# Where two layers of a transformer meet: the first weight cast behind the second block's norm, and the first block's squares all on ScalarE

## The chip, the cores and the metric

One core of a Trainium2 chip runs the whole program. The metric is the time of one execution on the device in microseconds (us), lower is better. Three runs of the kernel before gave 1561.30 to 1562.22 us, with a median of 1561.85 us.

## The reference

Six stages work on one sequence of 256 tokens with 1024 channels (the fifth also on a context of 256 tokens), all in float32:

```python
# stages: even, ffn0, fox, ffn1, even2, odd2
g = norm_gains[l]
h = rms_norm(x, g[0])
mix = mixer(h)                        # projections, a mixer, an out projection
x = x + rms_norm(mix, g[1])
h = rms_norm(x, g[2])
x = x + rms_norm(conv_ffn(h, ...), g[3])
...
h = rms_norm(x, g_pre) * (1 + scale) + shift     # before even2 and odd2
```

Between the out projection of one stage and the first projection of the next stands a short serial piece: the norm of the projection's output, the residual sum into `x`, the norm of the new `x`, and its turn into the layout that the next projection wants. This document calls it a meeting. The change is made there.

## The kernel before

**Projections.** TensorE multiplies float32 matrices as three products of split values: a high part (rounded to float32r) and a low part (the rest) of the activations, and the same of the weights. The weights come as a stream of chunks of 8 tiles of 128x128 (512 KB) into four buffers `RAWB`. ScalarE casts each chunk into `WH` (line 314, `cast_to(c)` casts all chunks up to number c), VectorE subtracts and writes `WL` (line 331, `rest_to(c)` likewise). `WH` and `WL` have three buffers each. The DMA queue asks for chunk c once chunk c-4 has its `WL`, and a matmul waits for both parts of its chunk. The first projection of a stage uses chunk `m.opens(k)` ("the first chunk" below), and it is used up in one projection of 8 x 3 matmuls; the next needs `m.opens(k) + 1` ("the second chunk").

**A meeting.** The 256 tokens are two blocks of 128 (`first`, `second`), each with two halves of 512 channels. Every engine has one queue, written out by hand, and works it off in order:

- ScalarE, `seam_act`: squares of the out projection's output (`put_out`, kind "o", line 432), squares of the new `x` (`taken_in`, kind "p", line 432), the root of each norm by Ln and Exp (`root_act`, lines 475 and 477), the first chunks' casts, then eight high parts of the turned `x` (`high_act`, line 547).
- VectorE, `seam_dve`: gain and residual (lines 500 and 508), the squares of the second half of the new `x` (`squares_dve`, line 442), `mean_dve` (line 465), a correction step of each root (`root_dve`, lines 489 to 494), a diagonal matrix with the root (`diagonal_dve`, line 525), `WL` of the first chunk, eight low parts (`low_dve`, line 559), `WL` of the second chunk, and copies of modulation rows (`mod_row_dve`, line 902).
- TensorE, `seam_pe`: matmuls of a modulation matrix (line 877), which fill the time, around the turns of the two blocks (`turn_pe`, line 535: 16 matmuls each, with `x` against the diagonal matrix). The turned values stand in four PSUM banks, two channel tiles in each.

The high and low parts are made in the order `TURNS = [0, 2, 4, 6, 1, 3, 5, 7]`, two tiles of one bank far from each other. A bank is given back by the low part of its odd tile:

```python
    if j % 2:
        k.ps.free(dve, s, "turned", q, i)
```

and the projection that follows takes a bank before its first matmul, then waits tile by tile, in the order `TURNS`, for high and low parts (`project`, lines 364 to 366).

`seams(k)` lists the meetings. Five run through the changed lines: the start of the program ("even", with no stage before it), and the ways into "ffn0", "fox", "ffn1" and "even2". The last of these has a shift (`m.shift`), and makes its parts with other functions; it casts its second chunk among the high parts already. The way into "odd2" has code of its own, which the change leaves alone.

Of the kernel before, what the change touches and what calls it, by code (L numbers as in the profile page):

```python
# [306 lines left out]
def cast_to(k, act, c):  # L307

    while k.cast <= min(c, len(k.ws.split) - 1):
        i = k.cast  # L310
        if k.ws.split[i]:
            act.wait_ge(k.s_w[i % RAW], 16 * (i // RAW + 1))
            act.wait_ge(*k.PE.at("weights", before(k, i)))
            act.e.copy(k.WH[:, i % SPL, :], k.RAWB[:, i % RAW, :]).then_inc(*act.done("wh", i))  # L314
        k.cast += 1
# [29 lines left out]
def before(k, i):  # L345

    return max((x for x in range(i % SPL, i - SPL + 1, SPL) if k.ws.split[x]), default=None)
# [70 lines left out]
def stat(k, s, kind, tb):  # L418


    a = 5 * (((STAGES.index(s) % 2) * 2 + "op".index(kind)) * 4 + tb)
    return [k.NS[:, a + i:a + i + 1] for i in range(5)]


def half(h):
    return slice(512 * h, 512 * h + 512)


def squares_act(k, act, s, kind, tb, h, src):

    junk = k.junk.take(act, s, kind, tb, h)
    act.e.activation(junk, src, ACT.Square, scale=1.0 / 32, accum_out=stat(k, s, kind, tb)[h]).then_inc(
        *act.done(s, kind, tb, "ss", h))
    k.junk.free(act, s, kind, tb, h)


def squares_dve(k, dve, s, tb):

    x = k.X[:, tb, half(1)]
    junk = k.gained.take(dve, s, "p", tb)  # L440
    dve.wait_ge(*dve.last())
    dve.e.tensor_tensor_reduce(junk, x, x, 1.0, 1024 * EPS, ALU.mult, ALU.add, stat(k, s, "p", tb)[1]).then_inc(
        *dve.done(s, "p", tb, "ss", 1))
    k.gained.free(dve, s, "p", tb)


def squared_by_dve(s, kind, tb):

    return kind == "p" and (tb == 3 if s == "odd2" else s in SEAM_BANKS and tb < 2)


def mean_parts(k, s, kind, tb):

    c0, c1, v, r, w = stat(k, s, kind, tb)
    if squared_by_dve(s, kind, tb):
        return c0, c1, 1.0 / 1024, k.ACT.at(s, kind, tb, "ss", 0), k.DVE.at(s, kind, tb, "ss", 1)
    return v, c1, 1.0, k.DVE.at(s, kind, tb, "v"), k.ACT.at(s, kind, tb, "ss", 1)
# [10 lines left out]
def root_act(k, act, s, kind, tb):  # L468

    first, second, scale, first_in, second_in = mean_parts(k, s, kind, tb)  # L470
    r = stat(k, s, kind, tb)[3]
    act.wait_ge(k.s_cs, 16)
    act.wait_ge(*first_in)
    act.wait_ge(*second_in)
    act.e.activation(r, second, ACT.Ln, bias=first, scale=scale).then_inc(*act.done())
    act.wait_ge(*act.last())
    act.e.activation(r, r, ACT.Exp, bias=k.c_half, scale=-0.5).then_inc(*act.done(s, kind, tb, "r0"))
# [19 lines left out]
def gained_dve(k, dve, s, tb, h, src, gain):  # L497

    t = k.gained.take(dve, s, tb, h)
    dve.e.scalar_tensor_tensor(t, src, NEG_ROOT2, gain, ALU.mult, ALU.mult).then_inc(*dve.done(s, "gained", tb, h))  # L500
# [12 lines left out]
def x_ready(k, eng, prev, tb, h):  # L513

    if prev is None:
        eng.wait_ge(k.s_x[tb], 16)
    else:
        eng.wait_ge(*k.DVE.at(prev, "x", tb, h))
# [20 lines left out]
def high_act(k, act, s, q, j, hi, gain, shift=None):  # L539

    i, c = j // 2, 256 * (j % 2)
    if shift is None:
        act.wait_ge(k.s_ng, 16)
        act.wait_ge(*k.PE.at(s, "turned", q, i, 1))
        if j % 2:
            act.wait_ge(*k.DVE.at(s, "hl", q, j - 1))
        act.e.activation(hi, k.ps.of(s, "turned", q, i)[:, c:c + 256], ACT.Identity, scale=gain).then_inc(
            *act.done(s, "hh", q, j))
    else:
        act.wait_ge(*k.DVE.at(s, "shifted", q, j))  # L550
        act.e.activation(hi, k.whole(s, q).of(s, q, j), ACT.Copy).then_inc(*act.done(s, "hh", q, j))
# [31 lines left out]
def high_shifted_act(k, act, s, q, j, hi, gain, shift):  # L583


    i, c = j // 2, 256 * (j % 2)
    act.wait_ge(*k.PE.at(s, "turned", q, i, 1))
    if j % 2:
        act.wait_ge(*k.DVE.at(s, "hl", q, j - 1))
    act.e.activation(hi, k.ps.of(s, "turned", q, i)[:, c:c + 256], ACT.Identity, bias=shift, scale=gain).then_inc(  # L590
        *act.done(s, "hh", q, j))
    x = k.over.take(act, s, q, j)
    act.wait_ge(*act.last())
    act.e.activation(x, hi.bitcast(F32), ACT.Identity, bias=shift, scale=-1.0).then_inc(*act.done(s, "over", q, j))
# [28 lines left out]
SEAM_BANKS = {"ffn0": (0, 1), "fox": (2, 3), "ffn1": (4,), "even2": (5,)}  # L623
# [24 lines left out]
def seam_act(k, act, m):  # L648
    first, second = 2 * m.q, 2 * m.q + 1

    def put_out(tb, h):
        act.wait_ge(*k.PE.at(m.s, "out", tb, h))
        squares_act(k, act, m.s, "o", tb, h, k.ps.of(m.s, "out", tb, h))

    def taken_in(tb, h):
        x_ready(k, act, m.s, tb, h)
        squares_act(k, act, m.t, "p", tb, h, k.X[:, tb, half(h)])

    if m.s:
        put_out(first, 0)  # L660
        put_out(first, 1)
        root_act(k, act, m.s, "o", first)
        put_out(second, 0)
        if m.t:
            taken_in(first, 0)
            root_act(k, act, m.t, "p", first)
        put_out(second, 1)
        root_act(k, act, m.s, "o", second)
        if m.t:
            cast_to(k, act, m.opens(k))  # L670
            taken_in(second, 0)
            root_act(k, act, m.t, "p", second)
    else:
        for tb in (first, second):
            taken_in(tb, 0)
            taken_in(tb, 1)
            root_act(k, act, m.t, "p", tb)
    if m.t:
        cast_to(k, act, m.opens(k) + (not m.shift))
        for n, j in enumerate(TURNS):  # L680
            if m.shift and n % 2 == 0:
                high_shifted_act(k, act, m.t, m.q, j, m.high(j), m.gain(j), m.shift(j))
            else:
                high_act(k, act, m.t, m.q, j, m.high(j), m.gain(j), m.shift and m.shift(j))
            if n == 3:
                cast_to(k, act, m.opens(k) + 1)


def seam_dve(k, dve, m, gain=0, rows=None):
    first, second = 2 * m.q, 2 * m.q + 1  # L690

    def gained(tb, h):
        dve.wait_ge(*k.ACT.at(m.s, "o", tb, "ss", h))
        gained_dve(k, dve, m.s, tb, h, k.ps.of(m.s, "out", tb, h), rows[h] if rows else k.T[4 + h][:, :])
        k.ps.free(dve, m.s, "out", tb, h)

    if m.s:
        dve.wait_ge(k.s_gain, 32 * gain)
        mean_dve(k, dve, m.s, "o", first)
        gained(first, 0)  # L700
        gained(first, 1)
        root_dve(k, dve, m.s, "o", first)
        residual_dve(k, dve, m.s, first, 0)
        residual_dve(k, dve, m.s, first, 1)
        if m.t:
            squares_dve(k, dve, m.t, first)
        mean_dve(k, dve, m.s, "o", second)
        if m.t:
            mean_dve(k, dve, m.t, "p", first)
        gained(second, 0)  # L710
        if m.t:
            root_dve(k, dve, m.t, "p", first)
            diagonal_dve(k, dve, m.t, first, m.diag[0])
        gained(second, 1)
        root_dve(k, dve, m.s, "o", second)
        residual_dve(k, dve, m.s, second, 0)
        residual_dve(k, dve, m.s, second, 1)
        if m.t:
            squares_dve(k, dve, m.t, second)
    elif m.t:  # L720
        mean_dve(k, dve, m.t, "p", first)
        root_dve(k, dve, m.t, "p", first)
        diagonal_dve(k, dve, m.t, first, m.diag[0])
    if m.t:
        mean_dve(k, dve, m.t, "p", second)
        root_dve(k, dve, m.t, "p", second)
        diagonal_dve(k, dve, m.t, second, m.diag[1])
        rest_to(k, dve, m.opens(k))
        for n, j in enumerate(TURNS):
            if m.shift and n % 2:  # L730
                i = TURNS[n - 1]
                whole_dve(k, dve, m.t, m.q, j, m.gain(j), m.shift(j))
                low_shifted_dve(k, dve, m.t, m.q, i, m.low(i), m.gain(i))
            elif not m.shift:
                low_dve(k, dve, m.t, m.q, j, m.high(j), m.low(j), m.gain(j))
            if n == (3 if m.shift else 7):
                rest_to(k, dve, m.opens(k) + 1)
        for b in SEAM_BANKS[m.t] if m.s else ():
            mod_row_dve(k, dve, b)
# [2942 lines left out]
```

## Time and profile before

| | |
|---|---|
| median of the runs | 1561.85 us |
| the profiled execution | 1562.59 us |
| its span on the core | 1560.8 us |
| TensorE matmuls busy | 1520.0 us, 97% |
| VectorE busy | 1050.2 us, 67% |
| ScalarE busy | 835.2 us, 54% |
| mean granted TensorE clock | 0.997 |

The profiled execution has 1.8 us outside its span. Timelines give the start and length of each instruction or group of equal instructions, and in brackets the idle time of the engine ahead of it with what ended that wait. The four meetings with a stage before them lie at about 118 to 134, 319 to 335, 452 to 471 and 683 to 702 us; the start lies at 0 to 18 us.

### The profile page before, as it was taken

What the parts mean: (1) busy time and instruction counts of PE and PEld (TensorE: products, weight loads), DVE (VectorE), ACT (ScalarE), POOL (GpSimd) and SP (SyncE); (2) the same over time, 40 slices, a digit from 0 to 9 for tenths busy, and PEclk for the clock granted to TensorE, in tenths of its full rate; (3) what the DMA queues carried; (4) which work ended last, traced back from release to release, by engine and by line L of the source; (5) the groups of instructions that cost most, each with busy time, mean ns of one, the idle gap of its engine ahead of it and who ended that gap; (6) DMA issues with size and microseconds to landing.
All of it is one profiled execution on the core that took longest, in us unless ns stands there. A gap on an engine that the chain in (4) does not pass through costs nothing.

```text
span 1560.8 us, 23320 instructions
## 1 busy us (share of the span) xinstructions
PE 1520.0 (97%) x9044; PEld 1310.9 (84%) x9044; DVE 1050.2 (67%) x1928; ACT 835.2 (54%) x1518; POOL 197.5 (13%) x190
## 2 busy tenths in 40 slices
PE   7999999999999999999999999999998999999998
PEld 7988999979879888878888888787888888888887
DVE  6687777786768777875666567623646865555664
ACT  6876555565666546563333356634336264646564
POOL 0110111110000234412212000000003010000010
PEclk9999999999999999999999999999999999999999
DMA  7566666565346544653221211134322334333343
GB/s 263 163 235 224 224 221 206 187 209 192 114 159 228 184 154 158 201 163 103 84 70 54 81 53 44 53 95 130 100 95 95 122 112 132 117 121 121 102 136 121
DMA packets 64210, 219.54 MB, mean 141 GB/s; under 512 B 8155, under 2 KB 10459, under 8 KB 63973
## 3 DMA queue, kind: packets, MB, share of 16 engines
q1 hardware_dynamic: 60784, 214.27, 41.3%
q10 hardware_dynamic: 3316, 3.79, 0.8%
q8 instruction: 72, 1.18, 0.3%
q14 instruction: 38, 0.30, 0.1%
HBM read 216.93 MB, written 1.06 MB: 140 GB/s over the span
## 4 chain that ended last, share of the span: by engine, by line
PE 78%; DVE 11%; ACT 7%; issue 2%; DMA 1%; POOL 1%; SPq 0%; DVEq 0%; ACTq 0%; POOLq 0%
PE PS L364 22%; PE PS L366 22%; PE PS L365 22%; DVE WL L331 4%; PE PS L2986 3%; ACT WH L314 2%; PE PS L535 1%; PE PS L2323 1%; PE PS L2300 1%; PE PS L2255 1%; DVE AR L1619 1%; PE PS L3016 1%; PE PS L2310 1%; ACT AR L1814 1%; POOL AR L2114 1%
## 5 line engine op out<-in xcount | busy, mean ns | idle before, releaser
L331 DVE TENSOR_TENSOR WL<-RAWB,WH 128x1024 fp32r<-128x1024 f32 x345 | 432.2, 1256 | 220.3 <-ACT WH L314 214.5
L364 PE MATMUL PS<-RH,WH 128*128 128x256 f32 (+1 forms) x1560 | 497.2, 319 | 8.3 <-DVE RH L559 3.0
L366 PE MATMUL PS<-RH,WL 128*128 128x256 f32 (+1 forms) x1560 | 489.7, 314 | 0.0
L365 PE MATMUL PS<-RH,WH 128*128 128x256 f32 (+1 forms) x1560 | 489.6, 314 | 0.0
L314 ACT CAST WH<-RAWB 128x1024 fp32r<-128x1024 f32 x346 | 359.5, 1042 | 190.0 <-PE PS L366 177.5
L364 PEld LDWEIGHTS PS<-RH,WH 128*128 128x128 f32 x1560 | 297.7, 191 | 32.8 <-issue 5.5
L365 PEld LDWEIGHTS PS<-RH,WH 128*128 128x128 f32 x1560 | 297.9, 191 | 18.1 <-issue 0.2
L366 PEld LDWEIGHTS PS<-RH,WL 128*128 128x128 f32 x1560 | 297.6, 191 | 18.0
L364 PE MATMUL PS<-WH,RH 128*128 128x512 f32 (+1 forms) x768 | 303.5, 395 | 3.5 <-DVE WL L331 1.2
L365 PE MATMUL PS<-WL,RH 128*128 128x512 f32 (+1 forms) x768 | 296.1, 386 | 0.0
L366 PE MATMUL PS<-WH,RH 128*128 128x512 f32 (+1 forms) x768 | 295.9, 385 | 0.0
L364 PEld LDWEIGHTS PS<-WH,RH 128*128 128x128 f32 x768 | 144.6, 188 | 39.0 <-issue 5.5
L366 PEld LDWEIGHTS PS<-WH,RH 128*128 128x128 f32 x768 | 144.3, 188 | 29.5
L365 PEld LDWEIGHTS PS<-WL,RH 128*128 128x128 f32 x768 | 144.5, 188 | 28.5 <-issue 1.9
L1619 DVE SCALAR_TENSOR_TENSOR AR<-PS,PR,AR 128x255 f32<-128x255 f32 (+1 forms) x176 | 84.6, 481 | 48.6 <-ACT AR L1543 45.2
L1543 ACT ACTIVATE AR<-PS,PR 128x256 f32<-128x256 f32 x88 | 49.5, 563 | 110.0 <-PE PS L366 109.9
L1670 POOL TENSOR_TENSOR AR<-AR 128x256 f32<-128x256 f32 x44 | 57.0, 1298 | 276.0 <-ACT AR L1561 276.0
L3384 POOL TENSOR_TENSOR AR<-AR 128x512 f32<-128x512 f32 x16 | 21.5, 1346 | 290.0 <-ACT AR L3103 290.0
L2986 PE MATMUL PS<-AR 128*128 128x257 f32 x224 | 50.4, 379 | 0.0
L535 PEld LDWEIGHTS PS<-AR,X 128*128 128x128 f32 x256 | 32.4, 205 | 20.1 <-DVE NS L465 9.5
L535 PE MATMUL PS<-AR,X 128*128 128x128 f32 x256 | 34.9, 294 | 13.8 <-DVE NS L465 9.0
L2986 PEld LDWEIGHTS PS<-AR 128*128 128x128 f32 x224 | 42.3, 189 | 6.5
(384 smaller groups left out, 1608.1 us busy)
## 6 DMA issues: line engine op xcount, KB each, us to landing
RAWB<-ws SPq DMA_DIRECT2D x370, 512.0 KB, 3.5
AR<-ws SPq DMA_DIRECT2D x20, 512.0 KB, 4.9
X<-ws SPq DMA_DIRECT2D x4, 512.0 KB, 5.4
TMP<-gains SPq DMA_DIRECT2D x8, 256.0 KB, 4.7
AR<-stabilizers ACTq DMA_DIRECT2D x16, 128.0 KB, 3.0
CS<-cs SPq DMA_DIRECT2D x1, 1216.0 KB, 7.2
X<-x SPq DMA_DIRECT2D x2, 512.0 KB, 4.1
AR<-dec ACTq DMA_DIRECT2D x2, 512.0 KB, 5.8
```

Of the source, the lines that this page charges most:

```text
L314: act.e.copy(k.WH[:, i % SPL, :], k.RAWB[:, i % RAW, :]).then_inc(*act.done("wh", i))
L331: eng.e.tensor_tensor(k.WL[:, i % SPL, :], k.RAWB[:, i % RAW, :], k.WH[:, i % SPL, :].bitcast(F32), ALU.subtract).then_inc(*eng.done("wl", i))
L364: pe.e.matmul(o, wh, xh, start=first, stop=False)
L365: pe.e.matmul(o, wh, xl, start=False, stop=False)
L366: return pe.e.matmul(o, wl, xh, start=False, stop=last)
L535: t = pe.e.matmul(b[:, 256 * j + 128 * n:256 * j + 128 * n + 128], k.X[:, 2 * q + n, c:c + 128], dg, start=True, stop=True)
L1543: act_(g, k.ps.of(s, "up", m)[:, 0:256], ACT.Identity, bias=k.P("fcb", l * 44 + m), scale=k.P("fcw", (l * 3 + 2) * 44 + m)).then_inc(*act. ...
L1619: v.scalar_tensor_tensor(g[:, d:256], b[:, 0:256 - d], k.P("fcw", (l * 3 + 2 - d) * 44 + m), g[:, d:256], ALU.mult, ALU.add).then_inc(*dve ...
L1670: pool.e.tensor_tensor(L.GV.of(s, j), L.GV.of(s, j), L.GV.of(s, j + 22), ALU.mult).then_inc(*pool.done(s, "gated", j))
L1814: act_(x[:, 0:end], x[:, 0:end], ACT.Exp, bias=nm, scale=-1.0, accum_out=su).then_inc(*act.done(s, "exp", h, qb))
L2986: mm = pe.e.matmul(b, L.WW[d][:, n, 128 * qb:128 * qb + 128], L.value(h, n), start=n == 2, stop=n == blocks_seen[-1])
L3384: pool.e.tensor_tensor(W[:, 2:4, :], W[:, 2:4, :], L.ST[h % 2][:, 2:4, :], ALU.mult).then_inc(*pool.done(s, "wc", h, p - 1))
```

## The change

In `seam_act` the cast of the first chunk moves from between the root of the second block's output norm and the squares of the second block's new `x` to behind the root of these squares. Where the meeting has no shift, the cast of the second chunk moves from ahead of the eight high parts to behind the fourth of them. The squares of both halves of the first block's new `x` are ScalarE's; before, the second half was VectorE's. In `seam_dve` the `WL` of the second chunk moves, in meetings without a shift, from behind the eighth low part to behind the sixth.

```diff
 def squared_by_dve(s, kind, tb):
 
-    return kind == "p" and (tb == 3 if s == "odd2" else s in SEAM_BANKS and tb < 2)
+    return kind == "p" and (tb == 3 if s == "odd2" else s in SEAM_BANKS and tb == 1)
...
         if m.t:
             taken_in(first, 0)
+            taken_in(first, 1)
             root_act(k, act, m.t, "p", first)
         put_out(second, 1)
         root_act(k, act, m.s, "o", second)
         if m.t:
-            cast_to(k, act, m.opens(k))
             taken_in(second, 0)
             root_act(k, act, m.t, "p", second)
...
     if m.t:
-        cast_to(k, act, m.opens(k) + (not m.shift))
+        cast_to(k, act, m.opens(k))
         for n, j in enumerate(TURNS):
...
         residual_dve(k, dve, m.s, first, 1)
-        if m.t:
-            squares_dve(k, dve, m.t, first)
         mean_dve(k, dve, m.s, "o", second)
...
-            if n == (3 if m.shift else 7):
+            if n == (3 if m.shift else 5):
                 rest_to(k, dve, m.opens(k) + 1)
```

The line `if n == 3: cast_to(k, act, m.opens(k) + 1)` behind the fourth high part was there before. Without a shift it found the chunk cast already, and now it casts it.

## Rows read from the trace of the kernel before

**Rows 1.** The page, part 4: the chain that ended last.
```profile
PE 78%; DVE 11%; ACT 7%; issue 2%; DMA 1%; POOL 1%; SPq 0%; DVEq 0%; ACTq 0%; POOLq 0%
```

**Rows 2.** Timeline of ScalarE, 112 to 146 us: start, length, [idle before <-releaser].
```profile
123.67 0.30 ACT L475 ACTIVATE NS<-NS 128x1 f32<-128x1 f32 x1 [0.85 <-DVE NS L465]
...
126.31 1.05 ACT L314 CAST WH<-RAWB 128x1024 fp32r<-128x1024 f32 x1 [0.72 <-DMA RAWB<-ws]
...
128.65 0.30 ACT L475 ACTIVATE NS<-NS 128x1 f32<-128x1 f32 x1 [0.67 <-DVE NS L442]
...
130.92 3.27 ACT L547 ACTIVATE RH<-PS,PR 128x256 fp32r<-128x256 f32 x8 [0.71 <-PE PS L535]
```

**Rows 3.** The same, 132.4 to 134.3 us: the last five high parts.
```profile
132.26 1.93 ACT L547 ACTIVATE RH<-PS,PR 128x256 fp32r<-128x256 f32 x5
```

**Rows 4.** Timeline of VectorE, 112 to 146 us.
```profile
122.88 0.69 DVE L442 CUSTOM_DVE_ANT_0 TMP<-X 128x512 f32<-128x512 f32 x1 [0.15 <-DVE X L508]
...
127.85 0.69 DVE L442 CUSTOM_DVE_ANT_0 TMP<-X 128x512 f32<-128x512 f32 x1
...
131.42 3.39 DVE L559 SCALAR_TENSOR_TENSOR RH<-PS,PR,RH 128x256 fp32r<-128x256 f32 x8 [0.18 <-ACT RH L547]
```

**Rows 5.** Timeline of TensorE, 122 to 134 us.
```profile
125.29 2.02 PE L535 MATMUL PS<-AR,X 128*128 128x128 f32 x16 [0.33 <-DVE AR L525]
...
130.17 2.05 PE L535 MATMUL PS<-AR,X 128*128 128x128 f32 x16
133.69 0.39 PE L364 MATMUL PS<-RH,WH 128*128 128x256 f32 x1 [1.47 <-DVE RH L559]
```

**Rows 6.** Timeline of ScalarE, 308 to 345 us.
```profile
327.74 1.05 ACT L314 CAST WH<-RAWB 128x1024 fp32r<-128x1024 f32 x1 [1.92 <-DMA RAWB<-ws]
```

**Rows 7.** Timeline of TensorE, 314 to 345 us.
```profile
330.99 2.05 PE L535 MATMUL PS<-AR,X 128*128 128x128 f32 x16
334.51 0.39 PE L364 MATMUL PS<-RH,WH 128*128 128x256 f32 x1 [1.48 <-DVE RH L559]
```

**Rows 8.** Timeline of ScalarE, 456 to 485 us.
```profile
461.56 1.04 ACT L314 CAST WH<-RAWB 128x1024 fp32r<-128x1024 f32 x1 [2.15 <-DMA RAWB<-ws]
...
463.27 0.30 ACT L475 ACTIVATE NS<-NS 128x1 f32<-128x1 f32 x1
```

**Rows 9.** Timeline of VectorE, 455 to 485 us.
```profile
461.68 0.69 DVE L442 CUSTOM_DVE_ANT_0 TMP<-X 128x512 f32<-128x512 f32 x1
...
469.90 1.21 DVE L331 TENSOR_TENSOR WL<-RAWB,WH 128x1024 fp32r<-128x1024 f32 x1
```

**Rows 10.** Timeline of TensorE, 446 to 476 us.
```profile
464.78 2.61 PE L535 MATMUL PS<-AR,X 128*128 128x128 f32 x16 [1.87 <-DVE AR L525]
```

**Rows 11.** Windows: busy us of each engine, granted clock, DMA share, GB/s.
```profile
467.00:471.00 4.00, 4.00 (x26) 4.00 (x25) 3.55 (x7) 3.27 (x7) 0.00 (x0) 0.69 0.42 145
471.00:476.00 5.00, 5.00 (x43) 4.86 (x43) 3.78 (x6) 3.95 (x5) 0.00 (x0) 1.00 0.98 298
```

**Rows 12.** Timeline of ScalarE, 676 to 722 us.
```profile
692.34 1.05 ACT L314 CAST WH<-RAWB 128x1024 fp32r<-128x1024 f32 x1 [2.35 <-DMA RAWB<-ws]
...
694.04 0.29 ACT L475 ACTIVATE NS<-NS 128x1 f32<-128x1 f32 x1
```

**Rows 13.** Timeline of VectorE, 676 to 722 us.
```profile
692.24 0.69 DVE L442 CUSTOM_DVE_ANT_0 TMP<-X 128x512 f32<-128x512 f32 x1
```

**Rows 14.** Timeline of TensorE, 688 to 700 us.
```profile
695.55 2.05 PE L535 MATMUL PS<-AR,X 128*128 128x128 f32 x16 [2.06 <-DVE AR L525]
```

**Rows 15.** Timeline of ScalarE, 14 to 15.7 us.
```profile
13.80 1.93 ACT L547 ACTIVATE RH<-PS,PR 128x256 fp32r<-128x256 f32 x5
```

**Rows 16.** Timeline of VectorE, 0 to 26 us.
```profile
16.27 2.35 DVE L331 TENSOR_TENSOR WL<-RAWB,WH 128x1024 fp32r<-128x1024 f32 x2
```

**Rows 17.** Timeline of TensorE, 0 to 26 us.
```profile
17.54 0.39 PE L364 MATMUL PS<-RH,WH 128*128 128x256 f32 x1 [0.45 <-DVE WL L331]
```

**Rows 18.** Waits of TensorE, 20 to 110 us: total, times, longest.
```profile
PE PS L364 <- ACT AR L1165: 0.5, 1, 0.5
```

## The prediction

> **What bounds the kernel now.** I read the page first: 78% of the chain that ended last is TensorE's, 11% VectorE's and 7% ScalarE's [rows 1]. So the end moves only where the chain leaves TensorE, and at a meeting it does. I then read the three engines' timelines of each of the five meetings, and of each asked the same thing: what does TensorE wait for before the second turn, before the first projection, and before the second chunk?
>
> The way into ffn0 shows the pattern. The turn of the first block comes after 0.33 us of idle, put down to the diagonal matrix; the turn of the second block starts at 130.17 with no idle time to speak of; then TensorE idles 1.47 us, until a low part is done, and the projection starts at 133.69 [rows 5]. It is not the first low part: that one starts at 131.42, and eight of 0.48 us take 3.39 us, so they start every 0.42 us and the fifth ends at 133.58 [rows 4]. The fifth is the first of an odd tile, which gives the first PSUM bank back, and the projection cannot take a bank sooner. The way into fox has the same wait, 1.48 us, up to 334.51 [rows 7].
>
> **What the removed cast is worth.** It stands ahead of the squares of the second block's first half, and it waits for its weights: 0.72 us of idle before it into ffn0, 1.92 into fox, 2.15 into ffn1, 2.35 into even2 [rows 2, 6, 8, 12]. What it holds up is the last Ln. That Ln also needs VectorE's squares of the other half. Into ffn0 these start at 127.85 and the Ln at 128.65, 0.80 us later, and the wait is put down to them [rows 2, 4]: the cast costs nothing there. Elsewhere the Ln could follow VectorE's squares by the same 0.80 us:
>
> - ffn1: squares at 461.68, Ln possible at 462.48, it starts at 463.27 [rows 8, 9]: 0.79 us.
> - even2: squares at 692.24, possible at 693.04, it starts at 694.04 [rows 12, 13]: 1.00 us.
> - fox: TensorE goes into its second turn at 330.99 without a wait [rows 7]. The modulation matmuls ahead of it set that time, so an earlier norm is worth nothing.
>
> TensorE waited 1.87 us (ffn1) and 2.06 us (even2) for the diagonal [rows 10, 14], more than the gain, so at these two all of it arrives.
>
> **What the moved squares are worth.** VectorE loses 0.69 us less 0.08 of overlap per meeting, and gets a `mean_dve` instruction of 0.15 us, which runs in the shadow of its wait. But its next dependent step, the correction of the first block's root, waits for the Ln and Exp of ScalarE, and ScalarE gets 0.63 us of squares in exchange. It could start these at about 122.80, when the second half of `x` is there (VectorE's squares of it began at 122.88 [rows 4]); with the accumulator's read they end at about 123.53, and the Ln at 123.55 instead of 123.67 [rows 2]. VectorE's squares had ended at 123.57 [rows 4]. So the first diagonal is some 0.12 to 0.2 us earlier, not 0.6. I take 0.15. The second block's chain hangs behind it on VectorE, so this lead reaches the second turn into ffn0 (0.15), ffn1 (0.94 with the above) and even2 (1.15), and not into fox.
>
> The first chunk's cast now ends about 0.3 us behind the last Exp plus 1.03; into ffn0 it takes the place of the second chunk's, in a gap in which ScalarE waits for the turn anyway. `WL` of the first chunk then starts about 0.1 us later relative to the diagonal and ends when the first high part does: nothing. It never starts later than before in absolute time, so SP's queue, which asks for chunk c+4 behind it, is not held. POOL has parts of this only into even2, and moves with it.
>
> **What the second chunk's cast costs.** This is the term on the other side. It lay ahead of the high parts, in the time of the turn. Now it lies between the fourth and the fifth high part, and the fifth is that of tile 1, whose low part gives the bank back. Into ffn0 the fourth starts at 132.26, and five take 1.93 us, one every 0.36 [rows 3]. The cast would start at 132.59 (an instruction of 0.47 us lets the next start after 0.33), take 1.03 and let the fifth high part start at 133.54. Its low part follows 0.50 us behind (130.92 to 131.42 was the first one's distance [rows 2, 4]), at 134.04 instead of 133.10, and TensorE starts 0.59 us behind that start, at 134.63. That is 0.92 us late. Term by term:
>
> - ffn0: +0.92 less the lead of 0.15: +0.77. TensorE then needs the sixth to eighth tile every 0.36 us; with `WL` (1.21) between the sixth and seventh low part they are ready by about 136.2 and 136.6, and wanted at 136.8 and 137.1. Hidden, narrowly.
> - fox: +0.91, with no lead against it.
> - start: no bank is short, TensorE follows the low parts one by one and then waited for the `WL` of the second chunk up to 17.54 [rows 17]. Fourth high part at 13.80 [rows 15], cast at 14.13, fifth at 15.08, low parts five and six at 15.58 and 15.98, `WL` at 16.38 (it stood at 16.27 [rows 16], so it gains nothing by its new place), low parts seven and eight at 17.52 and 17.92, the last tile's matmuls until 18.89, and only then the second chunk: +1.35. Some of it comes back where TensorE waited 0.5 us for ScalarE a little later [rows 18]; ScalarE is 0.93 late by then, so about 0.22 is regained. +1.13.
> - ffn1: one modulation bank less is held, and the bank is not short. The eight low parts again end behind `WL`. With the turn 0.94 earlier, at 463.84, and the distances of ffn0 from there, the fourth high part is at 465.93, the fifth at 467.21 (1.28 behind it), low part six at 468.11, `WL` at 468.51, the eighth low part at 470.05, and the second chunk's matmuls at 471.02. Before, they waited for a `WL` that ended at 471.11 [rows 9]. Gain 0.15, if the clock holds. TensorE's granted clock was 0.69 from 467 to 471 [rows 11] and the turn took 2.61 us instead of 2.05 [rows 10]; if it is so again, the fourth high part waits for the slow turn and the sum is +0.41. I take +0.1.
> - even2: its second cast was among the high parts already. -1.15.
>
> Sum: 1.13 + 0.77 + 0.91 + 0.1 - 1.15 = +1.76 us. Other stages depend on these in order and shift with them; small later waits may take 0.2 back, so +1.6. The profiled execution would go from 1562.59 to 1564.2, and the median, 0.74 below it, from 1561.85 to 1563.45. Bounds of the terms: the cast in between costs at most its 1.03 us each (+0.3 in all), and at least, if high parts could pass more closely, some 0.7; the start may give back all but 0.9; ffn1 has -0.15 to +0.41. That makes the likeliest case's own range +0.6 to +2.6, 1562.4 to 1564.4.
>
> **The clock, a rule against this change.** TensorE's clock fell to a mean of 0.69, between its levels of 1.2 and 2.4 GHz, after the light modulation matmuls and 1.87 us of idle into ffn1 [rows 10, 11], but not after 2.06 us into even2. In 4 us it then issued 26 matmuls, against 43 in 5 us at clock 1.00 [rows 11], some 8 or 0.95 us short, plus 0.56 us for the turn. The Trainium skill ("TensorE: Matmul & The Clock Gate", Part 1) says that the gate sets the clock by how busy the engine has been of late, and that the slow level is the default. By it, the waits that grow from 1.5 to 2.4 us into ffn0 and fox are chances for a fall, and the shorter wait into ffn1 one for a clock that holds.
>
> **The rivals.**
> - *The split cast is hidden* (the fifth low part does not gate, or the high parts catch up). Then only the leads count: -0.15 - 0.94 - 1.15 = -2.2 us, 1559.6. Against it speak two waits of 1.5 us that end with a low part and fit the fifth to 0.1 us [rows 4, 5, 7]. 15%.
> - *Faster than can be measured*: as above, and VectorE's 0.61 us per meeting come off the chain in four places too, -2.4 more: -4.6, 1557.2. This is so if ScalarE's squares of the first block end well before VectorE needs the root. It decides from the point at which the Ln starts before 123.1; ScalarE has the second half of `x` only at 122.8. 5%.
> - *The clock falls into ffn0, fox or both*: 0.95 to 1.5 us each time, more if a whole projection of 24 matmuls runs at half rate (about 2.2). One: 1564.4 to 1565.7; both: up to 1567.9. 15%, most of it the single fall.
> - *No net change*: the terms cancel more closely than I have them, 1561.85 within 0.6. 10%.
> - *As forecast*: 55%.
>
> **How the numbers follow.** 0.2% is 3.1 us, about what a measurement of this kernel tells from no change. The forecast, the no-change case, nearly all of the hidden cast and about half of the clock case are within it: 0.82. Faster takes the second rival and a little of the first, 0.06; slower the rest of the clock case and what I have overlooked, 0.12. The predicted time is 1563.4. The range of 1560.2 to 1565.4 leaves out the faster rival, most of the hidden cast, and the dearer half of the clock case.
>
> **What the new profile would show.** Right: the fifth high part 1 us behind the fourth; TensorE's wait before the first projection at 2.4 us instead of 1.5 into ffn0 and fox; the second chunk's first matmul at about 18.9 at the start; no cast between the last two Ln and a diagonal 0.9 to 1.2 us earlier into ffn1 and even2; the first diagonal only 0.1 to 0.2 us earlier, with VectorE waiting for ScalarE's Exp. Wrong: a wait before the projection that has not grown, a first diagonal 0.5 us earlier, or a granted clock below 1 in windows where it was 1.00.

## The result and the profile after

The changed kernel takes 1568.15 us (median of five runs, 1565.51 to 1569.75) against 1561.85 us; the ratio on record is 1.0037, with a 95% interval of 1.0026 to 1.0048. It is slower by 6.3 us, and outside the range of 1560.2 to 1565.4 that I gave. The profiled execution took 1569.75 us, with a span of 1568.0 against 1560.8.

The first place to look is TensorE's line of clock in windows. This is an answer on the kernel after, two windows into ffn0, two into fox and one behind the way into ffn1 (length, busy time and count of each engine, granted clock, DMA share, GB/s):

```profile
136.00:138.00 2.00, 1.14 (x5) 1.14 (x6) 1.68 (x3) 1.98 (x5) 0.00 (x0) 0.67 0.16 64
138.00:140.00 2.00, 2.00 (x11) 2.00 (x10) 2.00 (x6) 1.73 (x2) 0.00 (x0) 0.50 0.35 63
...
340.00:342.00 2.00, 2.00 (x15) 2.00 (x16) 2.00 (x4) 1.45 (x3) 1.67 (x7) 0.87 0.00 0
342.00:344.00 2.00, 2.00 (x11) 2.00 (x11) 2.00 (x4) 0.00 (x0) 0.88 (x3) 0.50 0.70 190
...
478.00:480.00 2.00, 2.00 (x11) 2.00 (x11) 1.78 (x3) 1.84 (x3) 0.00 (x0) 0.51 1.03 259
```

A mean of 0.50 is the level of 1.2 GHz throughout the window. Below, such a stretch is called a fall of the clock. In the kernel before, the same windows read 1.00, so the last of the signs that I had named as "wrong" is there:

```profile
138.00:140.00 2.00, 2.00 (x20) 2.00 (x19) 1.93 (x4) 0.62 (x2) 0.00 (x0) 1.00 0.92 340
...
342.00:344.00 2.00, 2.00 (x11) 1.65 (x10) 2.00 (x2) 0.47 (x1) 0.00 (x0) 1.00 0.95 258
```

In 138 to 140 us TensorE issued 11 matmuls instead of 20. (In 342 to 344 both show 11: before, these were matmuls twice as wide, of the stage's second projection.) The fall into ffn0 begins ahead of the projection, in TensorE's wait: from 136.70 to 136.86 us the clock reads 0.50 already.

The starts of TensorE's turns and projections, in the trace of the kernel after, answer to [rows 5, 7, 10, 14, 17]:

```profile
127.54 2.02 PE L535 MATMUL PS<-AR,X 128*128 128x128 f32 x16 [0.79 <-DVE AR L525]
132.41 2.05 PE L535 MATMUL PS<-AR,X 128*128 128x128 f32 x16
136.86 0.58 PE L364 MATMUL PS<-RH,WH 128*128 128x256 f32 x1 [2.39 <-DVE RH L559]
...
335.55 2.05 PE L535 MATMUL PS<-AR,X 128*128 128x128 f32 x16
339.99 0.39 PE L364 MATMUL PS<-RH,WH 128*128 128x256 f32 x1 [2.39 <-DVE RH L559]
...
470.92 2.05 PE L535 MATMUL PS<-AR,X 128*128 128x128 f32 x16 [0.98 <-DVE AR L525]
...
702.89 2.05 PE L535 MATMUL PS<-AR,X 128*128 128x128 f32 x16 [0.97 <-DVE AR L525]
```

The two waits ahead of the projections grew from 1.47 and 1.48 us to 2.39 each; the waits ahead of the second turn into ffn1 and even2 shrank from 1.87 and 2.06 to 0.98 and 0.97. ScalarE's rows into ffn0 show why the first two grew, and answer to [rows 2, 3]: the second cast stands between two groups of four high parts.

```profile
130.90 0.29 ACT L475 ACTIVATE NS<-NS 128x1 f32<-128x1 f32 x1 [0.85 <-DVE NS L442]
...
131.43 1.03 ACT L314 CAST WH<-RAWB 128x1024 fp32r<-128x1024 f32 x1
133.16 1.81 ACT L547 ACTIVATE RH<-PS,PR 128x256 fp32r<-128x256 f32 x4 [0.71 <-PE PS L535]
134.88 1.03 ACT L314 CAST WH<-RAWB 128x1024 fp32r<-128x1024 f32 x1
135.81 1.57 ACT L547 ACTIVATE RH<-PS,PR 128x256 fp32r<-128x256 f32 x4
```

Both kernels issue the same 9044 matmuls in the same order, so each matmul can be laid beside its fellow in the other trace. How late it is in the kernel after, and what each step of lateness holds:

| matmul | before | later by | what came in between |
|---|---|---|---|
| first projection of the program | 13.73 | +0.55 | the turn ended at the slower rate this time, below |
| fourth chunk | 23.62 | +1.88 | +1.33, the split cast at the start (+1.66 at the second chunk, then 0.33 regained) |
| second turn into ffn0 | 130.17 | +2.24 | +0.36, below |
| first projection of ffn0 | 133.69 | +3.17 | +0.92, the split cast |
| next projection | 136.66 | +4.58 | +1.41, the clock |
| first projection of fox | 334.51 | +5.48 | +0.90, the split cast |
| a later chunk of fox | 359.80 | +7.01 | +1.53, the clock |
| second turn into ffn1 | 464.78 | +6.13 | -0.88, the first cast and the squares |
| second chunk of ffn1 | 471.17 | +7.15 | +1.02, the split cast, less the slow stretch that only the kernel before has there |
| 15 us on | 486.12 | +8.42 | +1.27, the clock |
| second turn into even2 | 695.55 | +7.34 | -1.08, the first cast and the squares |
| one of the last matmuls | 1554.55 | +7.16 | -0.18 |

Each of the two profiles has one more fall that changes nothing between them: at 562 us before and at 570 us after.

The 0.55 at the start is TensorE's turn at the slower rate. From 11 to 14 us it issued 17 matmuls, where the kernel before issued 22 (after, then before):

```profile
11.00:14.00 3.00, 3.00 (x17) 3.00 (x16) 0.60 (x3) 0.95 (x2) 0.00 (x0) 1.00 0.86 296
11.00:14.00 3.00, 3.00 (x22) 2.86 (x21) 0.98 (x4) 1.97 (x5) 0.00 (x0) 1.00 0.77 281
```

The clock column reads 1.00 in both, so here the count shows the rate and the column does not.

The 0.36 on the way to ffn0 is 0.53 more for the gains' transfer, on which VectorE's first step of this meeting waits, less a lead of 0.16. In the chain of waits (before, then after):

```profile
114.21 5.19 DMA TMP<-gains
116.02 5.72 DMA TMP<-gains
```

### The profile page after: what moved, and what is told of

It reads as the page before. It is cut to its first block, busy times and chain, and to the rows that moved or that the text cites. A ratio compares the mean times of both kernels' runs of the same rounds, so it can differ in the third digit from the quotient of the medians.

```text
span 1568.0 us, 23324 instructions
## 1 busy us (share of the span) xinstructions
PE 1524.2 (97%) x9044; PEld 1314.6 (84%) x9044; DVE 1049.8 (67%) x1924; ACT 837.9 (53%) x1526; POOL 197.1 (13%) x190
## 4 chain that ended last, share of the span: by engine, by line
PE 79%; DVE 10%; ACT 7%; issue 1%; POOL 1%; DMA 1%; ACTq 0%; SPq 0%; DVEq 0%; POOLq 0%
PE PS L364 22%; PE PS L366 22%; PE PS L365 22%; DVE WL L331 3%; PE PS L2984 3%; ACT WH L314 2%; PE PS L535 1%; PE PS L2321 1%; PE PS L2298 1%; PE PS L2253 1%; PE PS L3014 1%; PE PS L2308 1%; ACT AR L1812 1%; POOL AR L2112 1%; DVE AR L1617 1%
```

## The experiments

Ratios are to runs of the kernel before on the same chip. For e1 to e4 these had a median of 1562.52 us (27 runs, 1560.62 to 1565.47), for e5 to e8, on a second chip, 1562.48 (29 runs), for e9 to e11, on a third, 1562.57 (24 runs). These runs scatter more than the three that I predicted from: of the first chip's, the thirteen at a mean clock of 0.998 took 1561.23 to 1562.64, the ten at 0.997 took 1562.75 to 1565.47. So the clock makes most of the scatter, and I read profiles beside medians. One profile alone can mislead as well: those of e1, e2, e4 and e7 have a fall twice as long as the others at 652 to 666 us, worth 2.9 us, which neither the kernel before nor the kernel after shows. The steps below are therefore read at the meetings, and not from the ends of the profiles. An "offset" is how late a matmul is against the kernel before.

### One part of the change at a time: e1, e2, e3

e1 has the split alone:

```diff
-        cast_to(k, act, m.opens(k) + (not m.shift))
+        cast_to(k, act, m.opens(k))
...
-            if n == (3 if m.shift else 7):
+            if n == (3 if m.shift else 5):
                 rest_to(k, dve, m.opens(k) + 1)
```

> The kernel before, with one part of the change: the second chunk's cast between the fourth and the fifth high part, its WL behind the sixth low part. Theory A (the split cast is the loss, and the longer wait of TensorE behind it makes the clock fall): about 1.1 to 1.9 us late at the start and 0.9 us late into ffn0 and fox, 0.3 to 1 into ffn1, 3.2 to 4.2 us in all without the clock, and one or two more falls of the clock of 3.41 us at half rate than the kernel before has, 1.3 to 1.5 us each: 1565 to 1569 us. Theory B (the moved squares or the moved first cast are the loss, the split is hidden): within 0.6 us of the kernel before, 1561 to 1562.5. Theory C (the clock falls by chance of when the program's stretches come, whatever is changed): 3.2 to 4.2 us late and no more falls than before, 1565 to 1566.

Measured: 1568.48 us, ratio 1.0041 (1.0028 to 1.0053). It is as slow as the whole change. Its waits of TensorE on low parts are those of the kernel after (us in total, times, longest), where the kernel before has 3.0 us in two:

```profile
PE PS L364 <- DVE RH L559: 8.1, 6, 2.4
```

The matmuls are late by 0.92 more into ffn0 and by 0.92 into fox. The clock fell in the projection of ffn0, not in that of fox, though the wait was 2.4 us there too; and it fell at the start, at 18 us, where it had not in the kernel after:

```profile
18.00:21.00 3.00, 3.00 (x16) 3.00 (x16) 2.46 (x12) 1.43 (x2) 0.00 (x0) 0.50 0.96 350
138.00:140.00 2.00, 2.00 (x11) 2.00 (x11) 2.00 (x6) 1.76 (x2) 0.00 (x0) 0.50 0.30 68
341.00:343.00 2.00, 2.00 (x19) 2.00 (x17) 2.00 (x5) 0.56 (x1) 1.73 (x6) 1.00 0.20 31
```

Even its two runs at a mean clock of 0.998 took 1566.23 and 1567.50, on average some 5 us more than the thirteen runs of before at that clock: most of the split's cost is there at an equal mean clock.

e2 moves the first cast alone:

```diff
         if m.t:
-            cast_to(k, act, m.opens(k))
             taken_in(second, 0)
             root_act(k, act, m.t, "p", second)
```

> The kernel before, with one part of the change: the first chunk's cast behind the root of the second block's squares, right ahead of the second chunk's. Theory A: a gain of 0.8 us into ffn1 and 1.0 into even2; two casts of 1.03 us now follow the last Exp where the turn allows some 1.7, so 0.2 to 0.4 us are lost at each of ffn0, fox and ffn1: 1560.3 to 1561.5 us. Theory B (this is the loss): over 1563.

Measured: 1561.22 us, ratio 0.9991 (0.9982 to 1.0000). The second turn into ffn1 comes 0.80 us nearer; none of the expected loss of 0.2 to 0.4 shows at ffn0 or fox, where the offsets stay at -0.23.

e3 moves the squares alone:

```diff
-    return kind == "p" and (tb == 3 if s == "odd2" else s in SEAM_BANKS and tb < 2)
+    return kind == "p" and (tb == 3 if s == "odd2" else s in SEAM_BANKS and tb == 1)
...
             taken_in(first, 0)
+            taken_in(first, 1)
             root_act(k, act, m.t, "p", first)
...
-        if m.t:
-            squares_dve(k, dve, m.t, first)
```

> The kernel before, with one part of the change: ScalarE makes both squares of the first block. Theory A: the first diagonal 0.1 to 0.2 us earlier, and little of it reaches the end, since the first cast still waits for its weights: 1561 to 1562 us. Theory B (the squares are a gain of 0.6 us per meeting): 1559.5. Theory B2 (they are the loss): over 1563.

Measured: 1561.94 us, ratio 0.9998 (0.9989 to 1.0007): neither gain nor loss.

### The change without the split: e4

e2 and e3 together; both casts stand ahead of the high parts, the second `WL` behind the eighth low part.

> The changed kernel with the two casts together ahead of the high parts and the WL of the second chunk behind the eighth low part, as before the change. Theory A: the losses of the split (1.3 at the start, 0.9 into ffn0 and fox) and the falls of the clock behind the projection into ffn0 and fox are gone, and 0.9 into ffn1 and 1.1 into even2 are kept, less 0.2 to 0.4 at three meetings for two casts in a row: 1559.8 to 1561.3 us. Theory B (squares or first cast are the loss): 1564 or more. Theory C: the steps of theory A with an unforeseen number of falls.

Measured: 1560.91 us, ratio 0.9989 (0.9980 to 0.9997). In the profile the offsets stay at -0.6 up to fox and step by -0.88 into ffn1. The two casts in a row cost nothing: the high parts start 0.89 us behind the start of the turn, at 129.55, where it was 0.75 in the kernel before, and the eight of them make that up, with 3.13 us instead of 3.27 (ScalarE, into ffn0):

```profile
128.56 1.98 ACT L314 CAST WH<-RAWB 128x1024 fp32r<-128x1024 f32 x2
130.44 3.13 ACT L547 ACTIVATE RH<-PS,PR 128x256 fp32r<-128x256 f32 x8
```

So the split is the loss, and the other two parts are a small gain together.

### Is it the wait that makes the clock fall? e5, e9, e10

e5 and e9 leave the changed kernel as it is and fill TensorE's wait into ffn0 and fox with 14 or 9 matmuls that nobody reads (the trace shows two for each, 28 or 18):

```diff
             k.ps.drop(m.s, "out", 1, h)
+        if m.t in ("ffn0", "fox"):
+            spare = k.ps.place[(m.s, "out", 1, 1)]
+            for sem, value in k.ps.freed.get((m.s, "out", 1, 1), {}).values():
+                pe.wait_ge(sem, value)
+            for _ in range(FILL):
+                pe.e.matmul(k.ps.tiles[spare][:, 0:128], k.ident, k.ident, start=True, stop=True)
```

> The changed kernel, with 14 matmuls of 128x128 (about 1.8 us) into a free PSUM bank in TensorE's wait ahead of the first projection into ffn0 and fox, whose result nobody reads. All waits and casts stay as they are. Theory A (the wait of 2.4 us makes the clock fall in the projection behind it): no fall of the clock around 136 to 142 and 341 to 347 us, and the profile 1.3 to 1.5 us shorter for each fall that the changed kernel had there; median 1564.5 to 1566.5. Theory C (the falls come by chance or by place): they come as before the filling, 1567 to 1569.

> The changed kernel with 9 matmuls instead of 14 in the wait ahead of the projection into ffn0 and fox. The 14 took 3.29 us, 0.235 each, and ended 0.5 us after the fifth low part; 9 take 2.1 and end within the wait of 2.4 us. Theory A (the wait is what makes the clock fall behind it): no falls there, as with 14, and 0.5 us less at each of the two: median 1565.5 to 1567. Rival (the falls in the changed kernel were chance): as the changed kernel, 1567 to 1569.

Measured: with 14, 1567.12 us, ratio 1.0029 (1.0018 to 1.0039); with 9, 1565.82 us, ratio 1.0018 (1.0009 to 1.0027). Neither profile has a fall at these two projections. The 14 took 3.29 us and not the 1.8 that I expected, and put the projection off by another 0.5 us; by its ratio this version is not told apart from the changed kernel (1.0026 to 1.0048). With 9:

```profile
134.18 2.17 PE L763 MATMUL PS<-CS 128*128 128x128 f32 x18
136.73 0.39 PE L365 MATMUL PS<-RH,WH 128*128 128x256 f32 x1 [0.38 <-DVE RH L560]
```

```profile
138.00:140.00 2.00, 2.00 (x19) 2.00 (x18) 2.00 (x6) 1.69 (x3) 0.00 (x0) 1.00 0.37 86
340.00:342.00 2.00, 2.00 (x20) 2.00 (x18) 2.00 (x5) 0.36 (x1) 1.25 (x5) 1.00 0.42 104
```

The projection starts no sooner than in the changed kernel (4.4 us behind the start of the turn in both), and then runs at full rate: more work on the engine, less time. The changed kernel was not run again on this chip, so the two ratios compare across chips, and their intervals touch; the offsets of the two profiles show it more directly, which step at these projections by 0.92 each with 9 fillers and by 2.33 and 2.43 in the changed kernel.

e10 goes the other way: the kernel before, its casts untouched, with a longer wait, since VectorE makes the fourth low part three times over.

```diff
-                low_dve(k, dve, m.t, m.q, j, m.high(j), m.low(j), m.gain(j))
+                for _ in range(3 if n == 3 and m.t in ("ffn0", "fox") else 1):
+                    low_dve(k, dve, m.t, m.q, j, m.high(j), m.low(j), m.gain(j))
+                    if n == 3:
+                        dve.wait_ge(*dve.last())
```

> The kernel before, with the fourth low part made three times over on VectorE into ffn0 and fox, so that the fifth comes 1.0 to 1.3 us later; casts, squares and their places are those of before. It sets TensorE's wait ahead of the projection to about 2.5 to 2.8 us, as in the changed kernel, at these two meetings alone. Theory A: 1.0 to 1.3 us lost at each, and the clock falls behind the projection as in the changed kernel, up to 1.5 us each: profile with a fall at about 134 to 140 or 334 to 345 us, median 1564.5 to 1567.5. Rival (the falls come from something else in the split): 2.0 to 2.6 us lost and no such falls, 1564 to 1565.

Measured: 1566.00 us, ratio 1.0027 (1.0017 to 1.0037). TensorE waits 2.64 us at both places, its matmuls are late by 1.17 at each for the wait and by 1.46 at each for the clock, which fell at both:

```profile
133.99 0.58 PE L364 MATMUL PS<-RH,WH 128*128 128x256 f32 x1 [2.64 <-DVE RH L559]
```

```profile
134.00:136.00 2.00, 2.00 (x9) 2.00 (x10) 2.00 (x4) 1.99 (x2) 0.00 (x0) 0.50 0.00 0
...
338.00:340.00 2.00, 2.00 (x14) 2.00 (x13) 2.00 (x4) 0.30 (x1) 1.68 (x7) 0.68 0.00 0
```

Over all profiles: with a wait of 2.4 us or more ahead of these two projections the clock fell at its end or behind it five times of six (after 2 of 2, e1 1 of 2, e10 2 of 2); with a wait of 1.5 us or less, or a filled one, once in twenty (e8, below). The mean clock over all the runs of a kernel agrees: 0.9954 in the changed kernel (5 runs), 0.9979 and 0.9975 in e5 and e9 (8 and 11 runs), 0.9965 in e10 (8 runs), and 0.9973 to 0.9977 in the kernel before beside them.

The split cast makes two more places of this kind, where the projection has started and TensorE then follows the low parts: into ffn1 and at the start of the program. All five kernels with the split (after, e1, e5, e6, e9) wait there for low parts, 1.6 to 1.7 us in two waits; of the other eight, only e11 does at all, 0.2 us into ffn1. In the kernel after, into ffn1, the wait in total and then its two rows:

```profile
PE PS L364 <- DVE RH L559: 1.7, 2, 0.9
```

```profile
475.45 0.35 PE L364 MATMUL PS<-RH,WH 128*128 128x256 f32 x1 [0.72 <-DVE RH L559]
...
477.37 0.36 PE L364 MATMUL PS<-RH,WH 128*128 128x256 f32 x1 [0.94 <-DVE RH L559]
```

Behind these waits the clock fell in three of the five kernels into ffn1 (after at 478 us, e5 and e9 at 475) and in the other two at the start (e1 at 18, e6 at 20). None of the eight without the split has a fall at the start, and into ffn1 two of them have one (before at 466, e8 at 469), behind a wait for the diagonal of 1.9 and 3.0 us, which the change shortens to 1.0. No run changed these waits alone, so here the link is likely and not shown.

### What the fifth low part sets: e6, e7, e8

e6 puts the cast behind the fifth high part instead of the fourth.

```diff
-            if n == 3:
+            if n == (3 if m.shift else 4):
                 cast_to(k, act, m.opens(k) + 1)
```

> The changed kernel with the second chunk's cast behind the fifth high part instead of the fourth, in meetings without a shift. Theory A (the fifth low part gives the PSUM bank back and so sets the start of the projection): TensorE's wait ahead of the first projection into ffn0 and fox is 1.5 us again instead of 2.4, but the seventh and eighth low parts are late behind the WL, so the second chunk starts 0.6 us late into ffn0 and fox instead of 0.9; fewer falls of the clock there, as the wait is shorter. Median 1563.5 to 1566.5. Rival (any cast among the high parts costs its whole length, wherever): 0.9 us as before, 1567 to 1569.

Measured: 1565.63 us, ratio 1.0017 (1.0008 to 1.0026). The first wait is back at its old length, and a second one comes within the projection:

```profile
137.07 0.39 PE L364 MATMUL PS<-RH,WH 128*128 128x256 f32 x1 [1.48 <-DVE RH L559]
139.98 0.35 PE L364 MATMUL PS<-RH,WH 128*128 128x256 f32 x1 [0.49 <-DVE RH L559]
```

The fifth low part does set the start. But the second chunk comes 0.76 us late into ffn0 and 0.90 into fox, not the 0.6 that I expected: the rival's half of the truth is that the 0.9 us are then lost further on. What e6 saves is the clock, which fell at neither place; it fell at the start, from 20 to 23 us, worth 1.4.

e8 and e7 let the projection take the bank of the second block's output, free by then, instead of the next in the ring's order; e8 in the kernel before, e7 in the unsplit one.

```diff
         for h in range(2):
             k.ps.drop(m.s, "out", 1, h)
+        k.ps.n = k.ps.place[(m.s, "out", 1, 0)]
```

> The unsplit kernel (squares and first cast as changed, both casts ahead of the high parts), with the projection behind a meeting taking the PSUM bank of the second block's output, which is free, instead of the next in turn. Theory A (the projection waits for a bank, not for data): TensorE's wait of 1.5 us into ffn0 and fox shrinks to some 0.1 us and the first projection follows the low parts; the second chunk then waits for its WL, so 0.5 to 0.6 us are gained at each: 1559.3 to 1560.5 us, and 3.2 us of the clock's fall less likely. Rival (it waits for the low parts themselves): no change against the unsplit kernel, 1560.9.

> The kernel before with the same choice of bank and nothing else. Theory A: 0.5 to 0.6 us gained into ffn0 and into fox each: 1561.0 to 1561.5 against 1562.0 to 1562.5 of the kernel before. Rival: no change.

Measured: e7 1559.35 us, ratio 0.9979 (0.9970 to 0.9988); e8 1565.59 us, ratio 1.0014 (1.0004 to 1.0023). In both, the wait on the fifth low part is gone, and the second chunk of ffn0 starts 0.66 us nearer. Into fox nothing is gained, as TensorE runs into the copies of the modulation rows instead (e7, then e8):

```profile
337.36 1.05 PE L891 MATMUL PS<-CS,TMP 128*128 128x4 f32 x8 [1.05 <-DVE TMP L901]
```

```profile
337.52 1.06 PE L893 MATMUL PS<-CS,TMP 128*128 128x4 f32 x8 [1.05 <-DVE TMP L903]
```

That e8 is slower than the kernel before refutes my expectation for it. Its profile has a fall of the clock at 339 us, behind the wait of 1.05 us above and worth 1.6, 1.0 us of a longer gains transfer (6.17 instead of 5.19), and 1.1 us into ffn1, where the first cast waits 3.26 us for its weights instead of 2.15. Its mean clock over eleven runs was 0.9962, against 0.9975 of the kernel before; why the clock fell more often in this kernel, with its shorter waits, stays open.

### The version that the runs point to: e11

The unsplit kernel, with the free bank for ffn0 only (`if m.t == "ffn0":` ahead of the new line).

> The unsplit kernel with the free PSUM bank for the first projection into ffn0 alone; into fox, where the projection so advanced ended in a wait of 1.1 us for the copies of the modulation rows, the bank is the next in turn again. 0.6 us gained into ffn0: 1559.0 to 1560.5 us, no slower than the version with the free bank at both (1559.35). Rival (that version's gain was the clock's chance): 1561.

Measured: 1558.55 us, ratio 0.9973 (0.9964 to 0.9983), the fastest kernel of the study, 4.0 us under the kernel before. In its profile the second chunk of ffn0 starts at an offset of -0.09 where the second turn had +0.58, so 0.67 is gained there; the clock held throughout the profiled execution but for its last 3 us.

```profile
136.57 0.39 PE L364 MATMUL PS<-RH,WH 128*128 128x256 f32 x1 [0.45 <-DVE WL L331]
```

Part of its lead is the clock (mean 0.9988 in eleven runs, 0.9973 in the runs beside it); its interval overlaps that of e7, so the two are not told apart.

## Why the prediction was wrong

The mechanisms in the sum were right, and their sizes nearly so. The failing step is the weight that I gave the clock: a chance of 15%, for two meetings only, and nothing in the sum.

- **The split cast.** Predicted 0.92 late ahead of ffn0's projection and 0.91 ahead of fox's; measured 0.92 and 0.90. At the start, 1.13 predicted (1.35 less 0.22) and 1.33 measured (1.66 less 0.33). Into ffn1, +0.1 predicted for the second chunk against where fox left it, +0.14 measured (7.01 to 7.15). That is partly luck: the clock held up to the second chunk, and for that case the prediction had -0.15. e1 and e4 show that the split is the whole of the loss.
- **The removed cast and the moved squares.** 0.94 and 1.15 predicted for the second turn into ffn1 and even2, 0.88 and 1.08 (8.42 to 7.34) measured; the lead on the first diagonal was 0.16, where I took 0.15. VectorE then idles for ScalarE's Exp, as foreseen:

```profile
126.66 0.22 DVE L492 SCALAR_TENSOR_TENSOR NS<-NS 128x1 f32<-128x1 f32 x1 [0.56 <-ACT NS L477]
```

- **The sum without the clock.** With the lead at ffn0, 1.33 + 0.76 + 0.90 + 0.14 - 1.08 = 2.05 us, where the prediction said 1.76. The runs bear this out, as far as they go: at a mean clock of 0.995 four runs of the changed kernel average 1568.6 us and four of the eighty runs of before beside the experiments 1565.8; at 0.997 its one run took 1565.5 us, and thirty-two of before average 1563.4. At an equal clock 2.1 to 2.8 us of the 6.3 are left, on other chips and from few runs.
- **The clock.** This is the step that failed: "The clock falls into ffn0, fox or both", 15% and left out of the sum. It fell at both places, 1.41 and 1.53 us, and again at 478, 1.27, and at the start it made the projection 0.55 us late: 4.76 us of the 7.16. One fall had been priced at 0.95 to 1.5 us, about rightly; mis-sized was the chance, and missing were the other two places. The rows had shown one fall after 1.87 us of idle (into ffn1) and none after 2.06 (into even2), and waits that were to grow to 2.4; e10 against e5 and e9 shows that ahead of these projections a wait of that length mostly brings a fall. Into ffn1 the prediction had even counted on a chance that the clock would hold. It held behind the shorter wait for the turn, and fell behind the waits that the split puts into the projection, for which the prediction had no term. That link is likely, as said above, and not shown. The 0.55 is scatter: over the profiles of all the kernels the first projection's offset runs from -0.63 (e1, with the split) to +1.04 (e7, without it).
- **What was not foreseen** is the gains transfer, 0.53 us longer into ffn0. In the other traces it took 4.74 to 6.17 us, so it is scatter, not the change.

The range failed for the same reason: it left out the dearer half of a clock case of 15 in 100, when the change itself lengthened the two waits that make the case. Even the upper end for two falls, 1567.9, lies below the measured 1568.15.

## What to carry to other kernels

Before moving work into a row of small dependent steps, find the one step in it that the bound engine waits for, and count the moved work against that step: here it was the fifth of eight, for a PSUM bank, not for data (e7, e8 and e11 take the wait away with a free bank). Where TensorE's wait grows by a microsecond, price the clock behind it as a likely term and not as a mishap; a fall costs more than the wait. And when a kernel waits for a buffer, see whether a free one stands next to it in the ring before reordering engines.

## What the runs showed of the hardware

- A fall of TensorE's clock cost 1.3 to 1.6 us at the meetings, and it took little: waits of 2.4 us instead of 1.5 in front of a dense stretch, with light matmuls before them. With matmuls that nobody reads put into the wait it did not come (e5, e9: no fall at two places each). The Trainium skill ("TensorE: Matmul & The Clock Gate", Part 1) says that activity releases the throttle, and that the place of the change varies from run to run; the traces agree with both: the fillers kept the clock up, and in the five kernels with the same waits at the start and into ffn1 the clock fell in two at the one place and in three at the other.
- Runs of one kernel on one chip spread by some 5 us (1560.6 to 1565.5 us at mean clocks of 0.999 to 0.996), nearly as much as the whole effect, and most of it goes with the clock. The three runs that I predicted from, 1561.3 to 1562.2, did not show it.
- Two casts of 1.03 us in a row took 1.98 us, and two DMA transfers of 256 KB took 4.7 to 6.2 us at the same place of the program.
